# Diagonal products, a later value step and a slotted memory branch in a hybrid attention layer

## The chip, the cores and the metric

The kernel runs on 8 cores of one Trainium2 chip. Each core computes one batch element (2048 tokens, width 1024) with its own copy of the same program and exchanges nothing with the others. The metric is the device time in microseconds of the slowest core. The profile is that of one execution, taken on the slowest core (core 4).

## What is computed

One layer: half a SwiGLU feed-forward, a mixer of three branches, half a second feed-forward, a closing norm. The change touches two branches of the mixer. Cut from the reference:

```python
def _diff_attention(q, k, v, lam):            # 8 heads, two score maps r each, head 64, values 128
    for i in range(S // Q_BLOCK):             # blocks of 128 queries, keys up to their end
        s = einsum('bhrqd,bhrkd->bhrqk', q[..., q0:q1, :], k[..., :q1, :]) * scale
        mask = chunk_id[q0:q1, None] >= chunk_id[None, :q1]      # chunks of 64 tokens
        p = softmax(where(mask, s, -inf))
        a = p[:, :, 0] - lam * p[:, :, 1]
        outs.append(einsum('bhqk,bhkd->bhqd', a, v[:, :, :q1]))

def _mem_attention(q, k, v):                  # 4 heads of 256 into 256 memory tokens
    p = softmax(einsum('bshd,bmhd->bhsm', q, k) / sqrt(256))
    return einsum('bhsm,bmhd->bshd', p, v)

mk, mv = split(_rms(mem, mem_norm) @ mem_w_kv, 2)
mq = _rms(mq, mem_q_norm);  mk = _rms(mk, mem_k_norm)            # per head of 256
merged = g0 * ret_out + g1 * diff_out + g2 * (mo @ mem_w_o)      # g = sigmoid(gates + b)
x = x + merged @ w_out
```

After the differential attention each row is divided by its root mean square over the head's 128 values and scaled.

## The kernel before

The program is written engine by engine with semaphores; every engine runs its stream in program order. TensorE's stages in order: first feed-forward, retention, `apply` 1 (out projections and gate of retention), differential attention, `apply` 2, memory branch, `apply` 3, w_out, second feed-forward. A barrier of four engines (TensorE, ScalarE, VectorE, SyncE) stands between the mixer's stages; GpSimd goes through without one. In the profile `apply` 2 is the second of the three passes at L568 and L574.

**Weights** go through four slots of 1 MB in a fixed rotation (`plan_loads`). GpSimd issues each load in its own stream (`load`, L548) once the slot's former weights have been used, so a load stands behind GpSimd's arithmetic ahead of it. `app_w` is one eighth of a pass's weights (512 KB), `mem_kv` and `mem_q` are 1 MB each.

**Differential attention** (`diff_pe`, `diff_act`, `diff_dve`, `diff_pool`). A head has 8 query blocks of 256 in the order 3, 4, 2, 5, 1, 6, 0, 7; block qb has qb+1 steps, each over 256 keys, the last of them diagonal: 36 steps a head, 288 in all, 64 of them diagonal. Head 0 is projected ahead; after that, groups C of nine steps (r = 0 to 8) carry the next head's projections beside them (`beside`), through group 27, and groups 28 to 31 (the last head's steps) have none. Step s: `beside`; `scores(s+2)` (L1246, K 64); `values(s)` (L1272, L1273, L1275) from P, which ScalarE wrote with exp (L1360) into one of three buffers `PT`. A value product has 130 columns: 128 values and a column of ones, the sum. In a diagonal step the masked quarter is left out by splitting the product: L1272 (64 queries, all 128 keys) and L1273 (64 queries, 64 keys). Two PSUM banks (4 and 5) hold the sums of a block; VectorE's `end_difference` (L1442 to L1450) makes of them the difference, and only then (`d_ev`) may the next block's first values start. GpSimd squares it (L1537), VectorE reduces it (L1455, L1457), GpSimd takes the power -1/2 (L1545), VectorE scales (L1465), TensorE turns (L1227) and ScalarE copies the results of two blocks (L1345), once a group. The projected keys and queries: ScalarE copies (L1332), VectorE rotates (L1396 to L1398), GpSimd squares (L1522), VectorE reduces (L1405 to L1409), GpSimd power (L1529), VectorE scales (L1416), TensorE turns (L1216), VectorE copies (L1422).

**Apply** (`apply_pe`, `apply_act`, `apply_dve`): 32 units, each 8 gate products and 8 branch products of 512 columns; ScalarE's sigmoid (L586), VectorE's product (L597) and sum (L610).

**Memory branch** (`mem_pe` and others), all after the barrier that ends `apply` 2: SyncE loads the memory rows, 2 x 128; norm and transpose (L1589); keys and values (L1604) into one bank (ps[1]), with norm, gain and transpose (L1611) of keys. Then for each half (two heads): 16 query tiles, each projected (L1627), squared on ScalarE (L1708), reduced on VectorE (L1757, L1759), sqrt on ScalarE (L1716), reciprocal, norm and gain on VectorE (L1761, L1765, L1770), turned (L1644) and copied (L1720). Then 8 attention units of 512 queries: scores (L1658), exp (L1728), values (L1666) and sums (L1669), ln and exp for the reciprocal (L1733, L1735), VectorE's two products (L1791). Projection and attention don't overlap.

Of the kernel before, what the change touches and what calls it, by code (L numbers as in the profile page):

```python
# [14 lines left out]
S = 2048  # L15
# [11 lines left out]
COL_FFN1, COL_MIX, COL_FFN2, COL_MEMN, COL_BG, COL_SUBLN, COL_DQG = 0, 8, 16, 24, 32, 56, 57  # L27
NCOLS = 59
# [13 lines left out]
def _prep_weights(inp):  # L42
# [70 lines left out]
    def rest_gain(g):  # L113
# [7 lines left out]
        rest_gain(inp["diff_q_norm"][0]), rest_gain(inp["diff_k_norm"][0]),  # L121
    ]
# [432 lines left out]
def apply_pe(pe, K, a):  # L555
    for dc in range(8):
# [4 lines left out]
        for tb in range(NB):  # L561
# [14 lines left out]
            ins.then_inc(K.a_br, 1)  # L576


def apply_act(act, K, a):
    for u in range(32):  # L580
        n = 32 * (a - 1) + u
        bcol = COL_BG + (a - 1) * 8 + u // 4
        act.wait_ge(K.a_gate, n + 1)
        if u >= 2:
            act.wait_ge(K.a_t, n - 1)
        act.activation(K.SGa[u % 2], K.ps[2 + u % 2], AF.Sigmoid, bias=K.cols[:, bcol:bcol + 1]).then_inc(K.a_sig, 1)  # L586
        if a == 1:
            dtab_act(act, K, u)


def apply_dve(dve, K, a):
# [10 lines left out]
    for u in range(32):  # L602
# [11 lines left out]
        elif u >= 1:  # L614
            second(u - 1)
    if a > 1:
        second(31)
# [536 lines left out]
DENDS = {NSTEP * h + e: 8 * h + n for h in range(8) for n, e in enumerate(DBLOCK_END)}  # L1154


def diff_pe(pe, K):
# [92 lines left out]
    def values(s_):  # L1250
# [6 lines left out]
        pe.wait_ge(K.d_exp, s_ + 1)  # L1257
        if j == 0 and b > 0:

            pe.wait_ge(K.d_ev, b)  # L1260
        for r_ in range(2):
            for kt in range(2):
                for qt in range(2):
# [3 lines left out]
                    out, pt, v = ps[4 + r_][:, qt * 130:qt * 130 + 130], K.PT[s_ % 3][:, r_, c:c + 128], K.VTd[h % 2][:, 2 * j + kt, :]  # L1267

                    first = j == 0 and kt == 0 and qt == 0
                    if diag and kt == qt:  # L1270

                        pe.matmul(out[64:128], pt[:, 64:128], v, start=first, stop=True, skip_group_check=True)  # L1272
                        ins = pe.matmul(out[0:64], pt[0:64, 0:64], v[0:64], start=first, stop=True, skip_group_check=True)  # L1273
                    else:
                        ins = pe.matmul(out, pt, v, start=first, stop=False, skip_group_check=True)  # L1275
# [21 lines left out]
    def beside(s_):  # L1297
# [4 lines left out]
        if r == 2 and 1 <= C <= 28:  # L1302
# [6 lines left out]
        if r == 8 and ahead:  # L1309
            turn(2 * C + 8)  # L1310

    done = 0
    for s_ in range(8 * NSTEP):

        first = DSTEPS[s_ % NSTEP][1] == 0
        while done <= s_ + first:
# [4 lines left out]
        values(s_)  # L1321
# [3 lines left out]
def diff_act(act, K):  # L1325
# [22 lines left out]
    act.wait_ge(K.d_gain, 2)  # L1348
    for c in range(4):
# [3 lines left out]
    for s_ in range(8 * NSTEP):  # L1353
# [6 lines left out]
        act.activation(K.PT[s_ % 3][:, :, 0:n], K.ps2[s_ % 2][:, :, 0:n], AF.Exp, scale=0.125).then_inc(K.d_exp, 1)  # L1360
        if r == 2 and C < 28:
# [10 lines left out]
def diff_dve(dve, K):  # L1372
# [27 lines left out]
    def mean_squares(p):  # L1400
# [4 lines left out]
        dve.reduce_sum(ms(p), K.SQ[p % 2].rearrange("p (g d) -> p g d", g=8), AX.X).then_inc(K.d_red, 1)  # L1405
# [24 lines left out]
    def end_small(b):  # L1430
        o = 48 + 8 * (b % 2)
        return K.small[:, o:o + 2], K.small[:, o + 2:o + 4], K.small[:, o + 6:o + 8]

    def end_difference(b):
        L1, EL, MS = end_small(b)
        o0, o1 = (ps[4 + r_][:, 0:260].rearrange("p (q d) -> p q d", q=2) for r_ in range(2))
# [4 lines left out]
        A = K.A[b % 2].rearrange("p (q d) -> p q d", q=2)  # L1441
        dd.on(dve.reciprocal(L1, o1[:, :, 128]))  # L1442
        dve.tensor_scalar(EL, o0[:, :, 128], EPS ** 0.5, None, ALU.mult).then_inc(K.d_el, 1)
        dve.wait_ge(dd.sem, dd.n)
        for qt in range(2):
            dd.on(dve.tensor_scalar(A[:, qt, :], o1[:, qt, 0:128], o0[:, qt, 128:129], L1[:, qt:qt + 1], ALU.mult, ALU.mult))
        dve.wait_ge(dd.sem, dd.n)
        dve.scalar_tensor_tensor(A, A, NL, o0[:, :, 0:128], ALU.mult, ALU.add).then_inc(K.d_ev, 1)  # L1448
        dve.wait_ge(K.d_el, b + 1)
        dd.on(dve.tensor_tensor(EL, EL, EL, ALU.mult))  # L1450

    def end_mean(b):
        L1, EL, MS = end_small(b)
        dve.wait_ge(K.d_esq, b + 1)
        dd.on(dve.reduce_sum(MS, K.ASQ.rearrange("p (q d) -> p q d", q=2), AX.X))  # L1455
        dve.wait_ge(dd.sem, dd.n)
        dve.scalar_tensor_tensor(MS, MS, 1.0 / 128.0, EL, ALU.mult, ALU.add).then_inc(K.d_fms, 1)  # L1457

    def end_scale(b):
        L1, EL, MS = end_small(b)  # L1460
        C, half = divmod(b, 2)
        dve.wait_ge(K.d_fpow, b + 1)
        if C >= 2:
            dve.wait_ge(K.d_otr, C - 1)
        dve.tensor_tensor(K.AB[C % 2][:, half * 256:half * 256 + 256].rearrange("p (q d) -> p q d", q=2),  # L1465
                          K.A[b % 2].rearrange("p (q d) -> p q d", q=2), MS.to_broadcast([128, 2, 128]),
# [4 lines left out]
    dve.memset(K.small[:, 40:41], 1.0)  # L1471
    dve.tensor_tensor(K.small[:, 41:42], K.cols[:, COL_DQG:COL_DQG + 1], K.cols[:, COL_DQG + 1:COL_DQG + 2],
# [13 lines left out]
    for s_ in range(8 * NSTEP + 5):  # L1486
        C, r = divmod(s_, 9)
        if s_ - 1 in DENDS:
            end_difference(DENDS[s_ - 1])

        if r == 0 and 1 <= C <= 28:
            copy_turned(2 * C + 6)
        if r == 1 and 1 <= C <= 28:
            scale(2 * C + 7)
        if r == 3:
            if 1 <= C <= 28:
                copy_turned(2 * C + 7)
            if C < 28:
                rotate_parts(2 * C + 8)
        if r == 4 and C < 28:  # L1500
            mean_squares(2 * C + 8)
        if r == 6 and C < 28:
            scale(2 * C + 8)
            rotate_parts(2 * C + 9)
        if r == 7 and C < 28:
            mean_squares(2 * C + 9)
        if s_ - 3 in DENDS:
            end_mean(DENDS[s_ - 3])
        if s_ - 5 in DENDS:
            end_scale(DENDS[s_ - 5])  # L1510

# [652 lines left out]
```

## Time and profile before

| | us |
|---|---|
| median of 3 runs (lowest, highest) | 2975.94 (2914.27, 2976.92) |
| profiled execution | 2916.42 |
| its span, slowest core (core 4) | 2914.7 |
| spans of the 8 cores | 2897.6 to 2914.7 |
| mean granted TensorE clock, 8 cores | 0.943 to 0.954 |

The span runs from the first to the last instruction; the execution's time has 1.7 us around it. The granted clock is the share of full speed that TensorE was given. Busy times of matmuls contain the pipeline's end of each, so two products can overlap; the distance of their starts is the cost of one in a row of them.

### The profile page before, as it was taken

How to read it: one execution, taken by the hardware profiler on the slowest of the kernel's cores; microseconds unless marked ns; L12 is line 12 of the kernel's file. 1: busy time of each engine (PE TensorE's matmuls, PEld its weight loads, DVE VectorE, ACT ScalarE, POOL GpSimd, SP SyncE). 2: the span in 40 equal slices, each digit the busy share in tenths (PEclk: the TensorE clock that was granted, in tenths of full speed). 3: DMA queues.
4: the chain of work that ended last, by engine and by line, in shares of the span. 5: the costliest groups of instructions: out<-in, count | busy, mean ns of one | idle time of the engine just before them, and what ended most of it. 6: DMA issues, size and time to landing. Idle time of an engine off the chain costs nothing.

```text
span 2914.7 us, 46491 instructions; the slowest of 8 cores (2897.6 to 2914.7 us)
## 1 busy us (share of the span) xinstructions
PE 2566.0 (88%) x15473; PEld 1300.3 (45%) x15664; DVE 1387.0 (48%) x2781; ACT 965.8 (33%) x1515; POOL 443.0 (15%) x605
## 2 busy tenths in 40 slices
PE   3999999799999989979999998894566999999996
PEld 1444444344444434466666665441222444444442
DVE  1454445555656531166666664332543344343436
ACT  3211111534444431135555655321343233111113
POOL 1100000101111110054444442100000011000001
PEclk9999999899999989989999998896988999999998
DMA  8233310503032032210000000133000462322002
GB/s 189 42 44 47 48 26 11 149 1 44 1 44 30 1 46 42 36 20 13 13 13 9 9 9 9 15 58 65 15 1 8 101 131 51 44 44 44 8 1 116
DMA packets 87205, 116.52 MB, mean 40 GB/s; under 512 B 2880, under 2 KB 77632, under 8 KB 86976
## 3 DMA queue, kind: packets, MB, share of 16 engines
q0 software_dynamic: 76272, 76.58, 18.0%
q1 hardware_dynamic: 10704, 36.95, 3.7%
q8 instruction: 135, 2.21, 0.3%
q14 instruction: 94, 0.77, 0.1%
HBM read 173.33 MB, written 16.78 MB: 65 GB/s over the span
## 4 chain that ended last, share of the span: by engine, by line
PE 81%; DVE 7%; issue 4%; DMA 3%; ACT 3%; POOL 1%; DVEq 0%; ACTq 0%; another core or an unknown queue 0%; POOLq 0%; SPq 0%
PE ps L310 10%; PE ps L303 10%; PE ps L326 10%; PE ps L574 8%; PE ps L829 8%; PE ps L568 6%; PE ps L1275 5%; PE ps L824 4%; PE ps L1178 3%; PE ps L1246 3%; PE ps L652 2%; PE ps L1194 2%; PE ps L1272 2%; PE ps L1273 2%; DMA sb_slot<-ffn_u 2%
## 5 line engine op out<-in xcount | busy, mean ns | idle before, releaser
L368 ACT ACTIVATE sb_arena<-ps 128x512 f32<-128x512 f32 x176 | 104.8, 596 | 762.3 <-PE ps L303 762.3
L399 DVE TENSOR_TENSOR sb_arena<-sb_arena,ps 128x512 bf16<-128x512 f32 x176 | 121.0, 688 | 484.8 <-PE ps L310 476.7
L1360 ACT ACTIVATE sb_X<-ps 128x1024 bf16<-128x1024 f32 (+1 forms) x288 | 274.8, 976 | 187.8 <-PE ps L1246 186.6
L829 PE MATMUL ps<-sb_slot,sb_HT 128*128 128x512 bf16 x998 | 242.1, 382 | 16.4 <-ACT sb_arena L920 7.7
L310 PE MATMUL ps<-sb_HT,sb_slot 128*128 128x512 bf16 x883 | 214.0, 384 | 16.5 <-DMA sb_slot<-ffn_u 15.8
L326 PE MATMUL ps<-sb_slot,sb_arena 128*128 128x512 bf16 x937 | 216.5, 383 | 8.5 <-DVE sb_X L406 6.6
L406 DVE SCALAR_TENSOR_TENSOR sb_X<-ps,sb_X 128x512 f32<-128x512 f32 x288 | 193.7, 688 | 30.8 <-PE ps L326 24.7
L1275 PE MATMUL ps<-sb_X 128*128 128x130 bf16 x1920 | 180.4, 230 | 19.8 <-DVE sb_arena L1448 18.8
L303 PE MATMUL ps<-sb_HT,sb_slot 128*128 128x512 bf16 x752 | 185.3, 388 | 11.3 <-DMA sb_slot<-ffn_g 5.2
L568 PE MATMUL ps<-sb_HT,sb_slot 128*128 128x512 bf16 x750 | 183.7, 385 | 6.6 <-DVEq L181 3.2
L574 PE MATMUL ps<-sb_arena,sb_slot 128*128 128x512 bf16 x753 | 182.5, 383 | 0.8
L586 ACT ACTIVATE sb_arena<-ps,sb_cols 128x512 f32<-128x512 f32 x96 | 66.0, 687 | 292.4 <-PE ps L568 292.3
L829 PEld LDWEIGHTS ps<-sb_slot,sb_HT 128*128 128x128 bf16 x1024 | 97.5, 98 | 136.4 <-issue 28.6
L1275 PEld LDWEIGHTS ps<-sb_X 128*128 128x128 bf16 x1920 | 122.5, 101 | 77.9 <-issue 69.0
L610 DVE TENSOR_TENSOR sb_arena<-sb_arena,ps 128x512 f32<-128x512 f32 x80 | 55.0, 688 | 210.5 <-PE ps L574 210.5
L326 PEld LDWEIGHTS ps<-sb_slot,sb_arena 128*128 128x128 bf16 x960 | 93.6, 99 | 126.4 <-issue 19.7
L310 PEld LDWEIGHTS ps<-sb_HT,sb_slot 128*128 128x128 bf16 x896 | 88.7, 99 | 125.7 <-issue 22.9
L1178 PE MATMUL ps<-sb_slot,sb_HT 128*128 128x256 bf16 x1024 | 135.2, 286 | 1.2 <-SPq L181 1.2
L824 PE MATMUL ps<-sb_HT,sb_slot 128*128 128x512 bf16 x495 | 121.0, 383 | 2.4 <-issue 0.5
L326 PE MATMUL ps<-sb_arena 128*128 128x512 bf16 x436 | 106.3, 395 | 17.8 <-DVE sb_X L406 8.2
L1529 POOL TENSOR_TENSOR sb_small<-sb_small,sb_neghalf 128x8 f32<-128x8 f32 x64 | 109.9, 1717 | 73.6 <-DVE sb_small L1409 71.1
L303 PE MATMUL ps<-sb_HT,sb_arena 128*128 128x512 bf16 x501 | 120.5, 380 | 0.6
(229 smaller groups left out, 3899.6 us busy)
## 6 DMA issues: line engine op xcount, KB each, us to landing
xs<-sb_X SPq DMA_DIRECT2D x4, 2048.0 KB, 7.7
sb_slot<-app_w POOLq DMA_DIRECT2D x16, 512.0 KB, 5.4
y<-sb_X SPq DMA_DIRECT2D x16, 512.0 KB, 2.8
sb_slot<-ffn_d POOLq DMA_DIRECT2D x7, 1024.0 KB, 15.2
sb_slot<-ffn_u POOLq DMA_DIRECT2D x6, 1024.0 KB, 12.7
sb_X<-x SPq DMA_DIRECT2D x3, 2048.0 KB, 31.6
sb_slot<-app_r POOLq DMA_DIRECT2D x8, 768.0 KB, 7.8
sb_slot<-diff POOLq DMA_DIRECT2D x8, 768.0 KB, 7.5
```

The source lines that it names most:

```text
L303: ins = pe.matmul(K.ps[cnt % 2], wg[:, k, cs], K.HT[:, k, tbs], start=k == 0, stop=k == 7)
L310: ins = pe.matmul(K.ps[2 + cnt % 2], wu[:, k, cs], K.HT[:, k, tbs], start=k == 0, stop=k == 7)
L326: ins = pe.matmul(K.ps[4 + oc % 3], K.AT[b % 2][:, c, t4 * 128:(t4 + 1) * 128], wd[:, c, nh * 512:(nh + 1) * 512], start=c == 0, stop=c == ...
L399: dve.tensor_tensor(K.AT[b % 2][:, c, :], K.SG[cnt % 2], K.ps[2 + cnt % 2], ALU.mult).then_inc(K.f_mul, 1)
L406: dve.scalar_tensor_tensor(xs, K.ps[4 + oc % 3], 0.5, xs, ALU.mult, ALU.add).then_inc(K.f_add, 1)
L568: ins = pe.matmul(K.ps[2 + u % 2], wv[:, nb, k, :], K.HT[:, k, tbs], start=k == 0, stop=k == 7)
L574: ins = pe.matmul(K.ps[u % 2], wv[:, half, k, :], K.BTS[half][:, k, tbs], start=half == 0 and k == 0, stop=half == nb - 1 and k == 7)
L824: ins = pe.matmul(ps[bank], wqk[:, k, j + (0 if what == "q" else 2), :], K.HT[:, k, tbs], start=k == 0, stop=k == 7)
L829: ins = pe.matmul(ps[bank], K.HT[:, k, ts_], w[:, k, :], start=k == 0, stop=k == 7)
L1178: ins = pe.matmul(bank[:, (u % 2) * 256:(u % 2) * 256 + 256], K.HT[:, k, t * 128:(t + 1) * 128], w[:, k, 0:256], start=k == 0, stop=k == 7)
L1275: ins = pe.matmul(out, pt, v, start=first, stop=False, skip_group_check=True)
L1360: act.activation(K.PT[s_ % 3][:, :, 0:n], K.ps2[s_ % 2][:, :, 0:n], AF.Exp, scale=0.125).then_inc(K.d_exp, 1)
```

## The change

Differential attention:

- The diagonal step's value products are whole. The masked quarter of P (keys 64 to 127, queries 0 to 63 of each map and tile) is filled with zeros by a ScalarE copy after the exp (`d_msk`).
- `values(s-1)` stands behind `scores(s+2)`, where `values(s)` stood; the loop has one more step.
- At a block's end VectorE copies the two banks of sums to SBUF (`end_copy`), each copy frees its bank; the difference, the squares with their sums (`accum_out`) and the scaling work from SBUF. GpSimd's square is gone; it adds the eps term ahead of the power.
- VectorE's and GpSimd's streams are written by groups in place of steps. One buffer of squares (`SQ`) in place of two. The two turns of a group stand at r = 0 and 3 (before 8 and 2).

Memory branch:

- Rows, norm, keys and values go into the units of `apply` 2 (`mem_early_*`), with PSUM banks 4 to 7. SyncE loads the rows after barrier 3, into two buffers. Their weights lie between those of `apply` 2 in the rotation.
- The gains of query and key norm are multiplied into the turned keys. Norms use GpSimd's square and power, no sqrt or reciprocal.
- Queries: 40 slots. Slot i projects tile i, turns tile i-3, and from slot 8 on takes scores or values of one attention unit. The exp takes both key tiles at once (1024 columns).

```diff
@@ diff_pe
-        pe.wait_ge(K.d_exp, s_ + 1)
-        if j == 0 and b > 0:
-            pe.wait_ge(K.d_ev, b)
+        if diag:
+            pe.wait_ge(K.d_msk, b + 1)
+        else:
+            pe.wait_ge(K.d_exp, s_ + 1)
         for r_ in range(2):
+            if j == 0 and b > 0:
+                pe.wait_ge(K.d_ev, 2 * b - 1 + r_)
...
-                    if diag and kt == qt:
-                        pe.matmul(out[64:128], pt[:, 64:128], v, start=first, stop=True, skip_group_check=True)
-                        ins = pe.matmul(out[0:64], pt[0:64, 0:64], v[0:64], start=first, stop=True, skip_group_check=True)
-                    else:
-                        ins = pe.matmul(out, pt, v, start=first, stop=False, skip_group_check=True)
+                    ins = pe.matmul(ps[4 + r_][:, qt * 130:qt * 130 + 130], K.PT[s_ % 3][:, r_, c:c + 128],
+                                    K.VTd[h % 2][:, 2 * j + kt, :], start=j == 0 and kt == 0 and qt == 0,
+                                    stop=diag and kt == qt, skip_group_check=True)
...
-        values(s_)
+        if s_ > 0:
+            values(s_ - 1)
@@ diff_act
+        if j == qb:
+            act.wait_ge(K.d_exp, s_ + 1)
+            act.activation(K.PT[s_ % 3][64:128, :, :].rearrange("p r (k q) -> p r k q", k=2)[:, :, :, 0:64], zeros,
+                           AF.Copy).then_inc(K.d_msk, 1)
@@ diff_dve
+        for r_ in range(2):
+            dve.tensor_copy(K.EV[b % 2][r_], ps[4 + r_][:, 0:260]).then_inc(K.d_ev, 1)
...
+        for qt in range(2):
+            dd.on(dve.scalar_tensor_tensor(e0[:, qt, 0:128], e1[:, qt, 0:128], CC[:, qt:qt + 1], e0[:, qt, 0:128], ALU.mult, ALU.add))
+        dve.wait_ge(dd.sem, dd.n)
+        for qt in range(2):
+            dve.scalar_tensor_tensor(e1[:, qt, 0:128], e0[:, qt, 0:128], 1.0 / 128.0, e0[:, qt, 0:128], ALU.mult, ALU.mult,
+                                     accum_out=MS[:, qt:qt + 1]).then_inc(K.d_fms, 1)
...
+    for C in range(33):
+        c = C % 4
+        new, turned = C < 28, 1 <= C <= 28
+        if turned:
+            copy_turned(2 * C + 6)
+        if C > 0:
+            block_end(2 * C - 1)
+        if turned:
+            scale(2 * C + 7)
+        if c == 3 and C < 32:
+            block_end(2 * C)
...
@@ diff_pool
+    for C in range(33):
+        h, c = divmod(C, 4)
+        if C < 28:
+            own = square(2 * C + 8)
...
+        if C > 0:
+            own = end_power(2 * C - 1)
+        if C < 28:
+            own = power(2 * C + 8)
+            own = square(2 * C + 9)
...
@@ apply_pe (and the same in apply_act, apply_dve)
+            if a == 2:
+                mem_early_pe(pe, K, u)
@@ mem_early_pe
+    kv = {10: 0, 11: 1, 18: 2, 19: 3, 24: 4, 25: 5, 28: 6, 29: 7}
+    if u in kv:
+        mem_kv_pe(pe, K, kv[u])
+    turn = {15: 0, 16: 1, 23: 2, 24: 3}
@@ mem_pool
+    load(pool, K, ("m", "kv", 0))
+    load(pool, K, ("a", 2, 4))
+    mem_square_pool(pool, K, 0, (K.m_rs, 2))
+    mem_square_pool(pool, K, 1, (K.m_sqr, 1))
+    mem_power_pool(pool, K, 0, (K.m_sqr, 2))
+    mem_power_pool(pool, K, 1, (K.m_pow, 1))
+    load(pool, K, ("m", "kv", 1))
+    load(pool, K, ("a", 2, 5))
+    load(pool, K, ("m", "kv", 2))
...
+    mem_power_pool(pool, K, 3, (K.m_pow, 3))
+    load(pool, K, ("a", 2, 6))
...
@@ mem_pe
+    for i in range(40):
+        if i < 32:
...
+            if i >= 2:
+                pe.wait_ge(K.m_raw, 4 + i - 1)
+            for k in range(8):
+                ins = pe.matmul(ps[i % 2], K.HT[:, k, t * 128:(t + 1) * 128], wv[:, k, :], start=k == 0, stop=k == 7)
+            ins.then_inc(K.m_q, 1)
+        if 3 <= i < 35:
+            mem_turn_pe(pe, K, 4 + i - 3)
+        what, a = mem_step(i)
```

## Rows read from the trace of the kernel before

**Rows 1.** The page, chain that ended last: share of the span by engine.
```profile
PE 81%; DVE 7%; issue 4%; DMA 3%; ACT 3%; POOL 1%; DVEq 0%; ACTq 0%; another core or an unknown queue 0%; POOLq 0%; SPq 0%
```
**Rows 2.** Busy time by stretch; columns as in the first line.
```profile
core 4: us, PE busy (x) PEld busy (x) DVE busy (x) ACT busy (x) POOL busy (x), PEclk, DMA share, GB/s
1297.00:1782.00 485.00, 457.27 (x5082) 321.98 (x5081) 309.13 (x923) 285.21 (x352) 237.29 (x224) 0.96 0.07 10
1782.00:1856.00 74.00, 51.17 (x461) 31.04 (x463) 23.39 (x81) 34.66 (x39) 12.40 (x18) 0.77 0.03 6
1856.00:1971.00 115.00, 111.81 (x501) 50.34 (x509) 41.25 (x64) 23.27 (x33) 6.56 (x8) 0.98 0.31 47
1971.00:2040.00 69.00, 29.68 (x93) 11.15 (x96) 12.71 (x26) 13.66 (x24) 2.50 (x3) 0.58 0.38 68
2040.00:2098.00 58.00, 35.57 (x188) 15.23 (x188) 35.67 (x77) 20.31 (x47) 1.48 (x2) 0.97 0.07 10
2098.00:2144.00 46.00, 28.25 (x87) 9.94 (x90) 10.57 (x17) 19.76 (x36) 0.00 (x0) 0.74 0.07 12
```
**Rows 3.** Timeline from 1500 us: start, us, engine, line, instruction.
```profile
1500.40 0.24 PE L1272 MATMUL ps<-sb_X 128*64 128x130 bf16 x1
1500.57 0.24 PE L1273 MATMUL ps<-sb_X 64*64 64x130 bf16 x1
1500.62 1.02 ACT L1360 ACTIVATE sb_X<-ps 128x1024 bf16<-128x1024 f32 x1 [0.57 <-PE ps L1246]
1500.74 0.23 PE L1275 MATMUL ps<-sb_X 128*128 128x130 bf16 x1
...
1502.11 1.05 PE L1178 MATMUL ps<-sb_slot,sb_HT 128*128 128x256 bf16 x8
...
1504.66 0.39 PE L1246 MATMUL ps<-sb_X 64*128 64x256 bf16 x4
...
1504.98 0.63 PE L1275 MATMUL ps<-sb_X 128*128 128x130 bf16 x8
```
**Rows 4.** Timeline, ScalarE: its copies of results at L1345, three of 32.
```profile
1345.49 0.69 ACT L1345 ACTIVATE sb_arena<-ps,sb_small 128x512 bf16<-128x512 bf16 x1 [0.43 <-PE ps L1227]
...
1775.25 0.69 ACT L1345 ACTIVATE sb_arena<-ps,sb_small 128x512 bf16<-128x512 bf16 x1 [0.43 <-PE ps L1227]
...
1844.40 0.69 ACT L1345 ACTIVATE sb_arena<-ps,sb_small 128x512 bf16<-128x512 bf16 x1 [0.97 <-PE ps L1227]
```
**Rows 5.** Groups by line: count, busy us, mean ns, idle time before.
```profile
L1522 POOL TENSOR_TENSOR sb_slot<-sb_arena 128x512 f32<-128x512 f32 x64 | 72.4, 1131 | 66.5 <-ACT sb_arena L1332 59.1 <-POOL sb_X L1537 3.7 <-POOL sb_small L1529 1.9
L1446 DVE TENSOR_SCALAR sb_arena<-ps,sb_small 128x128 f32<-128x128 f32 x128 | 47.2, 411 | 4.0 <-DVE sb_small L1442 0.8
L1545 POOL TENSOR_TENSOR sb_small<-sb_small,sb_neghalf 128x2 f32<-128x2 f32 x64 | 46.6, 729 | 18.3 <-DVE sb_small L1457 7.4 <-POOL sb_slot L1522 5.5 <-POOL sb_small L1545 2.1
L1416 DVE TENSOR_TENSOR sb_slot<-sb_arena,sb_small 128x512 bf16<-128x512 f32 x64 | 46.5, 727 | 45.4 <-POOL sb_small L1529 45.4
L1332 ACT ACTIVATE sb_arena<-ps 128x512 f32<-128x512 f32 x64 | 38.0, 594 | 46.8 <-PE ps L1178 23.8 <-DVE sb_slot L1416 22.9
L1448 DVE SCALAR_TENSOR_TENSOR sb_arena<-sb_arena,sb_small,ps 128x256 f32<-128x256 f32 x64 | 30.8, 481 | 7.3
```
**Rows 6.** Waits from 1782 to 1856 us: total, times, longest.
```profile
PE ps L1275 <- DVE sb_arena L1448: 11.2, 7, 1.7
```
**Rows 7.** Timeline from 2060 us: projection of query tiles in the memory branch.
```profile
2062.30 0.68 DVE L1757 TENSOR_REDUCE sb_small<-sb_arena 128x2 f32<-128x512 f32 x1
...
2062.85 1.89 PE L1627 MATMUL ps<-sb_slot,sb_HT 128*128 128x512 bf16 x8
...
2066.27 1.89 PE L1627 MATMUL ps<-sb_slot,sb_HT 128*128 128x512 bf16 x8
```
**Rows 8.** Loads: count, KB each, median us from issue to landing.
```profile
sb_slot<-app_w POOLq DMA_DIRECT2D x16, 512.0 KB, 5.4
...
sb_slot<-mem_kv POOLq DMA_DIRECT2D x4, 1024.0 KB, 8.4
```
**Rows 9.** One line: count, ns at least, median, at most.
```profile
L1397 DVE TENSOR_TENSOR sb_arena<-sb_arena,sb_dmask x64: 209/213/1064, 1238.8 to 1774.3; 128x64 f32<-128x64 f32 x64
```

## What is predicted

> **What bounds the kernel now.** I read the page first: 81% of the chain that ended last is TensorE [rows 1]. A share over 2915 us hides stages with different limits, so next I read the busy time by stretch [rows 2]. In the dense passes TensorE is busy for 97% of the time and at a granted clock near 1. The changed stages are different: the differential attention's steps run at 94% busy (457 of 485 us), its last head at 69% (51 of 74 us) though it has no projections beside it, and the memory branch (1971 us to the first product of the next pass at 2252 us, 281 us) at 43 to 61%, in parts of which the first stands at a clock of 0.58. The pass between them, 1856 to 1971, is full for TensorE, while ScalarE works 23 and VectorE 41 of its 115 us.
>
> Then the timeline inside a differential group. A diagonal step's values are ten products, eight of them halves (64 columns or 64x64) that start 0.17 us apart; from the first to the next projection it takes 1.71 us [rows 3]. An ordinary step's four scores take 0.32 us from their start to that of the values, whose eight whole products are 0.63 us with 0.22 for the last one alone, so they start 0.058 us apart and take 0.46 [rows 3]. Groups of nine steps come every 17.9 us: ScalarE's copies of results 2 and 26 lie 429.8 us apart, over 24 groups, and the last four groups take 69.2 us, 17.3 each [rows 4].
>
> **Differential attention, what is removed.** There are 64 diagonal steps, two to a group. Six whole products in place of ten cost 6 x 0.058 = 0.35 us (against 1.71), so each saves 1.36 us of TensorE, a group 2.7 us. Row: two products of equal width start 0.17 us apart as soon as their tile shape changes, 0.058 when it doesn't [rows 3]. The Trainium skill ("TensorEngine Tiling (Array Packing)", Key Properties) says that a change of tiling mode drains TensorE. By that rule the saving would be all of the 0.11 us beyond streaming, by the rows the same 1.36 us; the trace agrees.
>
> The second removal: TensorE's first values of a block wait until VectorE has turned the sums into a difference (L1442 to L1448, 1.6 us, of which two are L1446 at 0.41 and one L1448 at 0.48 [rows 5]). In the last head these waits are 11.2 us in 7 [rows 6]. Now the sums are only copied out (two copies of 260 columns, priced between L1446 and L1448 at 0.45 each [rows 5]) and the values stand one step later, so a step of 0.8 us covers the first copy.
>
> **What it adds.** ScalarE gets 64 zero fills of 256 columns: between 0.2 us (nothing but start-up) and the 0.59 us of the 512-column L1332; from the 1.02 us of 1024 columns and that row, 0.83 ns a column, I take 0.38 [rows 3, 5]. ScalarE is busy 285 of 485 us [rows 2], so two fills and their own-engine waits, about 1.1 us a group, have room, but the exponential behind each fill comes later, and scores two steps on wait for it. The third PT buffer is now read a step later, so the exponential of step s+2 waits for the values of s-1, which stand behind its own scores: a loop of 1.02 + 0.32 + 0.46 and two hops of 0.25, 2.3 us for two steps. TensorE's own work for two steps is 1.6 us plus what stands beside; only in the last head can this loop be the limit.
>
> VectorE gets more: per block end 0.9 of copies, 0.3 small, two combinations (0.35 each) and two squares with sum (0.37 each), the scaling 0.42, about 3.4 us where it was 2.6. VectorE was busy 309 of 485 us, 11.4 a group [rows 2]; it becomes 13.0. GpSimd loses the square of 256 columns and gains a small addition.
>
> **The group after.** TensorE's parts are 3.9 (keys and queries) + 2.0 (values) + 1.0 (turns) + 9 x 0.32 + 7 x 0.46 + 2 x 0.35 = 13.7 us; with the clock at 0.96 [rows 2] 14.2. VectorE's 13.0 with about 1.5 us of waits on GpSimd, in a fixed order, gives 14.5. Two orders that hang together do not reach the larger floor; I take 15.4, so (17.9 - 15.4) x 28 = 70 us. Bounds: 14.2 (104 us) and 17.9, nothing. The last four groups: nine steps of 1.2 to 1.5 us by the loop above, 12.3 a group, 20 us. Sum **-90**.
>
> **The pass with gate 2.** Moved into it are the memory rows' norm, 64 key and value products and 32 transposes. Eight products of 512 columns take 1.89 us, of which a single one would be 0.38 [rows 7], so in a row 1.73; 64 are 13.8; six groups of transposes 2.6. Everything on ScalarE, VectorE and GpSimd lies beside units of 3.5 us (115 / 32, with the start) in which they are mostly idle, so I cost it at nothing; uncovered it would be some 25 us, about 30 operations of 0.7 to 1.1. The loads do count: GpSimd issues app_w 6 only behind the power for key rows 3. VectorE reaches that at the end of unit 22: two operations of 0.69, the mean 0.84, two hops, power 0.70 [rows 5, 7] make 3.4 us, and the load needs 5.4 [rows 8], 8.8 in all, where TensorE wants the slot after unit 23, 3.8 us. Cost 5. Key load 1 has 8.4 us [rows 8] and three units: covered. SP's two loads of the memory rows now hold ScalarE back at unit 0: 1 us; bounds 0 and 7. Sum **+22**, bounds 16 and 32.
>
> **The memory branch.** Of now 281 us, a query tile takes 3.42 us, in which TensorE works 2.1 and waits for the chain of VectorE and ScalarE [rows 7], twice 16 tiles; eight attention units fill the 46 us from 2098 on, 5.7 each with one P buffer and nothing beside [rows 2], 16 of them. The rest, 69 us, is the branch's start [rows 2]: rows' norm, keys and values, with loads one behind another. That start leaves. What is left is 40 slots: a slot is a projection 1.73, a turn 0.38 and half the time scores 0.86 or sums and values 1.29, so 3.2 us of TensorE. The cycle that may be longer is VectorE scale 0.69, reduce 0.68, mean 0.17, GpSimd power 0.70, three hops: 2.8 us; a square of 1.05 on GpSimd lies beside it [rows 5, 7]. I take 3.3 for the 27 slots with attention, 3.0 for the first eight, 2.5 for five last ones without projection (12), then ln, exp, two products on VectorE (3.3), starting and closing (4): 89 + 24 + 12 + 7 = 132. Bounds: 118 (TensorE's 3.2 and 2.1) and 219 (below). Sum **-149**.
>
> A row speaks against it: VectorE's L1397 takes 0.21 us, but 1.06 at most, where a GpSimd square runs at the same time [rows 9]. The new squares and combinations read two SBUF tensors and meet such squares too. The Trainium skill ("GPSIMD Engine Reference", 1. Specifications) says that GpSimd shares its SBUF interfaces with VectorE where that has two SBUF inputs. The row agrees in this one operation.
>
> **Sum.** 2914.7 - 90 + 22 - 149 = 2697.7 us of span; with the 1.7 us between the span and the profiled execution's 2916.4 us it is 2699. The median of the runs shown is 2975.9, 2.0% above that execution, the fastest 2914.3. Were the median to lie as far above again, it would be 2754; the range includes it.
>
> **Rivals.**
> - VectorE paces both stages. For it: 13.0 of 15.4 us, in-order waits, the row of 1.06 us. Against: half its idle time now is waiting for TensorE. Each block end and each p then costs 1 us more: a group 17.0 (-25), last head -15, a slot 3.9 (34 x 0.6 = +20, so -129), pass +22: -147, 2769 us.
> - TensorE's floor is reached: -104 - 25 + 18 - 163 = -274, 2642 us. For it: the order has been laid out slot by slot, and in the present steps only 6% is idle.
> - The clock does not come back in the slots. Stretches of the branch with TensorE 43 and 61% busy stood at 0.58 and 0.74, one more with 61% at 0.97 [rows 2]. The slots' products are 32 x (1.73 + 0.38) + 16 x 2.15 = 102 us; at the lower level of 1.2 GHz they are 204, with 15 at the ends 219: -62, in all -130, 2786 us. Against: slots of 3.2 of 3.3 us are as dense as the passes at 0.98.
> - The change doesn't do what it says in the attention and ends slower. The mechanism is one: VectorE's order no longer follows the steps, and each block end waits for a product while turns and scales that TensorE waits for stand behind it. Its price per group is one such round, 3.4 + 0.7 + 0.7 us and hops, 5 us, on 17.9: it decides above 21.9 us a group ((149 - 22) / 32 = 4.0 more), where all else is eaten. With 5 us in each of 32 groups it is +160 + 22 - 149 = +33: 2949 us. Against: copies come first in a block end.
>
> **Chances.** Forecast 0.54, VectorE paces 0.22, floor 0.13, clock 0.07, slower 0.04. The likeliest gives 2699. Without the slower case 0.96 are left; the range goes from the floor to a little over the clock's case, 2640 to 2795, since the parts can miss by some 10 us each beside the cases. Faster by over 2% (below 2858, 0.98 of 2916; 2% is about what a measurement of this kernel tells from no change) has 0.95: 0.96 less a hundredth for a tail; within 2% 0.03, slower 0.02, halves of the last case and the tail.
>
> **What would show it.** In the profile after: no 64-wide products but the scores; a group of 15.4 us; VectorE near 13 us of it; no wait of first values over 1 us; one idle stretch of 5 us ahead of the pass's app_w 6; 132 us between the passes, a clock over 0.9 in it. Wrong would be: a wait for VectorE ahead of turns or first values in each group, slots near 4 us, or a low clock with full slots.

## The result and the profile after

| | before | after |
|---|---|---|
| median of runs | 2945.11 us (4 runs) | 2716.38 us (4 runs) |
| lowest, highest | 2911.82, 2976.92 | 2714.37, 2734.09 |
| profiled execution, its span | 2916.42, 2914.7 | 2714.37, 2712.8 |
| ratio after to before | | 0.934, 95% interval 0.927 to 0.941 |

Two of the four runs of before were slowed on part of the chip and raise its median; the ratio leaves such runs out. The change made the kernel faster by 6.6%. Forecast were 2699 us, in a range of 2640 to 2795.

The page after, chain that ended last, by engine, answers to [rows 1]:
```profile
PE 78%; DVE 10%; issue 5%; DMA 4%; ACT 2%; POOL 2%; DVEq 0%; ACTq 0%; POOLq 0%; SPq 0%
```
VectorE's share of the chain has risen. The stretches after, in the order of [rows 2]: the steps beside projections, the last head, the pass, the first slots of the memory branch, its middle, its end.
```profile
core 4: us, PE busy (x) PEld busy (x) DVE busy (x) ACT busy (x) POOL busy (x), PEclk, DMA share, GB/s
1280.00:1732.00 452.00, 392.22 (x4968) 289.34 (x4967) 327.93 (x1156) 317.02 (x414) 233.91 (x226) 0.98 0.08 13
1732.00:1786.00 54.00, 41.61 (x472) 26.07 (x469) 25.79 (x111) 41.08 (x51) 11.69 (x21) 0.87 0.07 11
1794.00:1933.00 139.00, 130.58 (x605) 58.62 (x603) 49.93 (x84) 31.31 (x47) 18.47 (x23) 0.95 0.44 72
1933.00:1958.00 25.00, 19.14 (x103) 8.60 (x103) 12.41 (x23) 9.12 (x16) 16.62 (x16) 1.00 0.14 22
1958.00:2038.00 80.00, 76.02 (x417) 35.73 (x415) 60.88 (x102) 56.09 (x90) 44.77 (x52) 0.98 0.09 14
2038.00:2054.00 16.00, 9.91 (x37) 3.77 (x38) 3.87 (x6) 7.18 (x10) 0.00 (x0) 0.90 0.00 1
```
The memory branch's middle is now as dense as a pass (76 of 80 us, clock 0.98). The attention's steps have become shorter and less dense, 87% busy for 94%. Where the stages begin, TensorE, timeline after (first scores, pass, memory slots, next pass):
```profile
1274.07 1.04 PE L1252 MATMUL ps<-sb_X 64*128 64x256 bf16 x8 [1.05 <-DVE sb_X L1435]
...
1792.54 3.57 PE L569 MATMUL ps<-sb_HT,sb_slot 128*128 128x512 bf16 x8 [1.07 <-ACTq L182]
...
1935.62 7.07 PE L1828 MATMUL ps<-sb_slot,sb_HT 128*128 128x512 bf16 x32 [2.60 <-SPq L182]
...
2050.18 2.87 PE L569 MATMUL ps<-sb_HT,sb_slot 128*128 128x512 bf16 x8 [2.36 <-DVEq L182]
```
Against the same places of before (1277.5, 1855.7 and 2251.7 us):

| stage | before | after | difference | forecast |
|---|---|---|---|---|
| attention, first scores to the pass | 578.2 | 518.5 | -59.8 | -90 |
| pass with gate 2, to its last product's end | 112.6 | 140.5 | +27.9 | +22 |
| memory branch, to the next pass | 283.3 | 117.2 | -166.1 | -149 |
| all else | | | -3.8 | 0 |
| span | 2914.7 | 2712.8 | -201.9 | -217 |

ScalarE's copies of results 2, 26 and 30, timeline after, answer to [rows 4]:
```profile
1336.51 0.69 ACT L1351 ACTIVATE sb_arena<-ps,sb_small 128x512 bf16<-128x512 bf16 x1
...
1730.00 0.69 ACT L1351 ACTIVATE sb_arena<-ps,sb_small 128x512 bf16<-128x512 bf16 x1 [0.60 <-PE ps L1233]
...
1782.38 0.69 ACT L1351 ACTIVATE sb_arena<-ps,sb_small 128x512 bf16<-128x512 bf16 x1 [0.21 <-PE ps L1233]
```
A group takes 393.5 / 24 = 16.4 us (before 17.9, forecast 15.4), one of the last head 13.1 (17.3, 12.3). What TensorE waited for from 1280 to 1732 us, waits after: total, times, longest.
```profile
PE ps L1222 <- DVE sb_slot L1429: 35.5, 27, 2.0
PE ps L1233 <- DVE sb_slot L1483: 20.7, 19, 2.2
PE ps L1252 <- ACT sb_X L1368: 2.6, 7, 0.4
```
These are the turn of keys and queries at r = 3 (L1222, for VectorE's scaling L1429) and the turn of results at r = 6 (L1233, for the scaling L1483). First values wait for nothing in this stretch. In the last head they wait for the copies L1456 2.7 us in 5, 1.7 at most, where it was 11.2 in 7 for the difference [rows 6]. A group from r = 0 on, timeline after:
```profile
1472.75 0.52 PE L1277 MATMUL ps<-sb_X 128*128 128x130 bf16 x6
...
1473.10 1.03 PE L1184 MATMUL ps<-sb_slot,sb_HT 128*128 128x256 bf16 x8
...
1473.44 0.43 DVE L1456 COPY sb_X<-ps 128x260 f32<-128x260 f32 x1 [0.15 <-PE ps L1277]
...
1474.99 1.40 DVE L1470 SCALAR_TENSOR_TENSOR sb_X<-sb_slot,sb_small,sb_X 128x128 f32<-128x128 f32 x2
...
1475.09 1.15 POOL L1553 TENSOR_TENSOR sb_slot<-sb_arena 128x512 f32<-128x512 f32 x1 [2.00 <-ACT sb_arena L1338]
...
1476.93 0.68 DVE L1429 TENSOR_TENSOR sb_slot<-sb_arena,sb_small 128x512 bf16<-128x512 f32 x1
...
1477.87 0.38 PE L1222 MATMUL ps<-sb_ident,sb_slot 128*128 128x128 bf16 x4 [1.13 <-DVE sb_slot L1429]
```
The six whole products of a diagonal step take 0.35 us to the next projection, where ten took 1.71 [rows 3]. The scaling L1429 stands behind a whole block end, 1473.44 to 1476.93, in which two combinations (L1470) take 1.40 us because a GpSimd square runs beside them; the turn waits for it.

### The profile page after: what moved, and what is told of

Its sections match the earlier page's. It is cut to its first block, busy times and chain, and to the rows that moved or that the text cites. A ratio compares the mean times of both kernels' runs of the same rounds, so it can differ in the third digit from the quotient of the medians.

```text
span 2712.8 us, 46464 instructions; the slowest of 8 cores (2696.2 to 2712.8 us)
## 1 busy us (share of the span) xinstructions
PE 2455.7 (91%) x15408; PEld 1247.3 (46%) x15408; DVE 1379.6 (51%) x2971; ACT 980.6 (36%) x1518; POOL 502.6 (19%) x681
## 4 chain that ended last, share of the span: by engine, by line
PE 78%; DVE 10%; issue 5%; DMA 4%; ACT 2%; POOL 2%; DVEq 0%; ACTq 0%; POOLq 0%; SPq 0%
PE ps L304 11%; PE ps L311 11%; PE ps L327 11%; PE ps L836 8%; PE ps L575 8%; PE ps L569 6%; PE ps L831 4%; PE ps L1277 3%; PE ps L659 2%; PE ps L1200 2%; PE ps L1252 2%; DMA sb_slot<-ffn_u 2%; PE ps L1828 2%; PE ps L1184 1%; DVE sb_X L1470 1%
## 5 line engine op out<-in xcount | busy, mean ns | idle before, releaser
L836 PE MATMUL ps<-sb_slot,sb_HT 128*128 128x512 bf16 x1024 | 244.5, 383 | 14.6 <-ACT sb_arena L927 7.7
L311 PE MATMUL ps<-sb_HT,sb_slot 128*128 128x512 bf16 x896 | 216.0, 385 | 13.7 <-DMA sb_slot<-ffn_u 13.7
L304 PE MATMUL ps<-sb_HT,sb_slot 128*128 128x512 bf16 x768 | 190.0, 392 | 11.7 <-DMA sb_slot<-ffn_g 6.8
L569 PE MATMUL ps<-sb_HT,sb_slot 128*128 128x512 bf16 x768 | 187.5, 388 | 11.9 <-DMA sb_slot<-app_w 7.5
L1277 PEld LDWEIGHTS ps<-sb_X 128*128 128x128 bf16 x2176 | 128.6, 99 | 64.0 <-issue 63.6
L311 PEld LDWEIGHTS ps<-sb_HT,sb_slot 128*128 128x128 bf16 x896 | 88.8, 99 | 124.2 <-issue 21.9
L304 PEld LDWEIGHTS ps<-sb_HT,sb_slot 128*128 128x128 bf16 x768 | 76.2, 100 | 104.9 <-issue 21.4
L569 PEld LDWEIGHTS ps<-sb_HT,sb_slot 128*128 128x128 bf16 x768 | 75.7, 99 | 104.7 <-issue 18.7
L831 PE MATMUL ps<-sb_HT,sb_slot 128*128 128x512 bf16 x512 | 122.7, 384 | 1.1 <-DVE sb_X L997 0.5
```

What stands on the lines that cost most here:

```text
L304: ins = pe.matmul(K.ps[cnt % 2], wg[:, k, cs], K.HT[:, k, tbs], start=k == 0, stop=k == 7)
L311: ins = pe.matmul(K.ps[2 + cnt % 2], wu[:, k, cs], K.HT[:, k, tbs], start=k == 0, stop=k == 7)
L569: ins = pe.matmul(K.ps[2 + u % 2], wv[:, nb, k, :], K.HT[:, k, tbs], start=k == 0, stop=k == 7)
L831: ins = pe.matmul(ps[bank], wqk[:, k, j + (0 if what == "q" else 2), :], K.HT[:, k, tbs], start=k == 0, stop=k == 7)
L836: ins = pe.matmul(ps[bank], K.HT[:, k, ts_], w[:, k, :], start=k == 0, stop=k == 7)
L1277: ins = pe.matmul(ps[4 + r_][:, qt * 130:qt * 130 + 130], K.PT[s_ % 3][:, r_, c:c + 128], K.VTd[h % 2][:, 2 * j + kt, :], start=j == 0 and ...
```

## Experiments

Times of each kernel are its profiled span on the slowest core; group and last head as above. "Ahead" is the time up to the first scores, "attention" and "pass" are the first two stages of the table above, on the same core.

| | span | ahead | attention | pass | group | last head | ratio to before, interval |
|---|---|---|---|---|---|---|---|
| before | 2914.7 | 1277.5 | 578.2 | 112.6 | 17.91 | 17.29 | |
| after | 2712.8 | 1274.1 | 518.5 | 140.5 | 16.40 | 13.10 | 0.934, 0.927 to 0.941 |
| e1 memory half only | 2773.7 | 1272.8 | 581.4 | 136.8 | 17.92 | 18.13 | 0.958, 0.947 to 0.970 |
| e2 products split again | 2776.9 | 1275.1 | 581.4 | 139.1 | 18.19 | 16.49 | 0.953, 0.948 to 0.957 |
| e3 values of step s | 2716.3 | 1275.9 | 520.1 | 139.3 | 16.69 | 11.49 | 0.933, 0.930 to 0.936 |
| e4 scaling first | 2719.4 | 1277.3 | 521.0 | 139.8 | 16.63 | 12.32 | 0.932, 0.927 to 0.936 |
| e5 and results' turn later | 2690.4 | 1277.5 | 491.8 | 139.9 | 15.57 | 12.20 | 0.922, 0.916 to 0.929 |
| e6 square on ScalarE | 2687.7 | 1268.4 | 497.4 | 141.1 | 15.65 | 12.87 | 0.922, 0.915 to 0.930 |
| e7 no fill | 2715.3 | 1278.5 | 518.5 | 137.3 | 16.50 | 12.64 | 0.931, 0.923 to 0.940 |
| e8 load first | 2708.3 | 1278.0 | 518.3 | 131.0 | 16.39 | 13.11 | 0.928, 0.920 to 0.937 |
| e9 = e5 + e6 + e8 | 2691.6 | 1268.3 | 511.3 | 129.3 | 16.23 | 12.17 | 0.922, 0.917 to 0.927 |
| e10 = e5 + e8 | 2682.2 | 1279.6 | 491.8 | 129.5 | 15.57 | 12.20 | 0.922, 0.915 to 0.929 |
| e11 results' turn later only | 2724.7 | 1279.0 | 526.1 | 139.5 | 16.69 | 12.97 | 0.935, 0.930 to 0.940 |
| e12 = e9, values of step s | 2700.5 | 1263.5 | 525.2 | 130.1 | 16.84 | 11.57 | 0.926, 0.921 to 0.931 |

The intervals reach 0.3 to 1.2% to each side, 8 to 34 us, so most experiments can't be told from one another by them. Smaller differences are read from the stages, groups and waits of one execution. "Ahead", which no experiment touches, differs by up to 16 us between the rows, so a small difference of spans is not by itself a gain; the stages tell more. A group is the same to 0.06 us on all eight cores of the changed kernel's execution and to 0.01 us in e5; in e4 it is 16.38 to 16.63 us.

**e1, one half alone.** `diff_pe`, `diff_act`, `diff_dve` and `diff_pool` and their buffers are those of before, the rest is changed.

> The memory branch and the pass ahead as changed, the differential attention as before. Theory A (the two halves add up): the time is that of the changed kernel, 2716 us, plus what its trace shows as the gain of the attention's steps, 578.2 - 518.5 = 60 us: 2776 us. Rival (part of the gain in the attention was only made possible, or taken back, by the other half, through the loads that GpSimd issues or through the clock): more than 15 us off that sum, so under 2761 or over 2791 us.

Measured 2773.7, 61 us above the changed kernel: the halves add up. The last head's 18.13 us, for 17.29, belong to a granted clock of 0.72 on that core, for 0.80; five of e1's eight cores have 17.3. What made up the memory half's gain was not taken apart: no run has only its moved start, or only its slots, and their shares are read from the traces alone.

**e2, the products split again.**
```diff
-                    ins = pe.matmul(ps[4 + r_][:, qt * 130:qt * 130 + 130], K.PT[s_ % 3][:, r_, c:c + 128],
-                                    K.VTd[h % 2][:, 2 * j + kt, :], start=j == 0 and kt == 0 and qt == 0,
-                                    stop=diag and kt == qt, skip_group_check=True)
...
+                    if diag and kt == qt:
+                        pe.matmul(out[64:128], pt[:, 64:128], v, start=first, stop=True, skip_group_check=True)
+                        ins = pe.matmul(out[0:64], pt[0:64, 0:64], v[0:64], start=first, stop=True, skip_group_check=True)
+                    else:
+                        ins = pe.matmul(out, pt, v, start=first, stop=False, skip_group_check=True)
```


> The changed kernel with the diagonal products split in halves again; fill, copies and order stay. Theory A (a group is TensorE's 14.2 us plus some 2.1 us of waits for turns that stand behind VectorE's block end): 1.36 us more in each of 64 diagonal steps is 87 us, of which those waits take back up to 2.1 us in 27 groups, 57 us: 30 to 45 us slower, about 2753 us, and the waits for turns get smaller. Rival B (TensorE's products alone set the pace): all of it comes back, +80 to 87 us, about 2800 us. Rival C (ScalarE's loop exp, scores, values, exp sets the pace): the halves lie in that loop, +60 us or more, and the waits for turns stay.

64 us slower, more than theory A expected and less than rival B. The turns' waits over the same 452 us of e2:
```profile
PE ps L1233 <- DVE sb_slot L1487: 15.6, 18, 2.1
PE ps L1222 <- DVE sb_slot L1433: 15.6, 18, 1.3
```
They fell from 56.2 to 31.2 us, so 25 of the 87 us of added TensorE time went into them, and 62 came through. This is A's mechanism with another size; the size would fit C as well, but C had the waits stay, and they fell. More telling is that e2 (all of the attention's change but the whole products) stands where e1 (none of it) stands, 581.4 us of attention in both: copies, later values and the new order together brought nothing that these stages show. The other way round, whole products in the order of before, was not run, so it is open whether the products need the rest of the change.

**e3, the values of step s.**
```diff
-    for s_ in range(8 * NSTEP + 1):
...
+    for s_ in range(8 * NSTEP):
...
-        if s_ > 0:
-            values(s_ - 1)
+        values(s_)
```


> The changed kernel with the values of step s in the place of those of s-1, as before; whole products, fill and copies stay. Theory A (the later values hide a block end's first copy and the fill): each of 64 block ends shows a wait of 0.6 to 1.0 us ahead of the next block's first values, and each diagonal step one of about 0.6 us for the fill: +40 to +70 us, about 2770 us. Rival C (the later values cost more than they hide, since the exponential of step s+2 waits for the values of s-1): 0 to -20 us, about 2705 us.

Neither came: 3.5 us slower. TensorE's waits in e3:
```profile
PE ps L1277 <- DVE sb_arena L1455: 25.9, 18, 3.3
PE ps L1222 <- DVE sb_slot L1428: 12.2, 14, 1.1
PE ps L1233 <- DVE sb_slot L1482: 11.7, 14, 1.6
```
First values wait 25.9 us for copies, as A says, but turns wait 32 us less. The group is 0.29 us longer (8 us in 28), the last head's 1.61 shorter (6 us in 4). Busy time by stretch on the slowest core, columns as above: e3 over the groups and over its last head.
```profile
1280.00:1732.00 452.00, 394.23 (x4869) 287.20 (x4867) 321.27 (x1134) 307.67 (x408) 230.14 (x223) 0.96 0.08 12
1739.94:1785.91 45.97, 35.76 (x475) 23.21 (x472) 26.29 (x112) 39.18 (x49) 12.76 (x21) 1.00 0.09 13
```
By them TensorE idles as long in a group as in the changed kernel (2.1 us for 2.2) and is busy longer (14.6 for 14.2), at a granted clock of 0.96 for 0.98. In the last head the clock is 1.00 for 0.87, and most of the 1.61 us is busy time (8.9 for 10.3); the waits for exp, 5.8 us for 5.2, did not fall. So both differences are mostly the clock's. That the loop through the third buffer of P costs anything in the last head is not shown.

**e4 and e5, VectorE's and TensorE's order.**
```diff
@@ diff_dve (e4, e5)
-            block_end(2 * C - 1)
+            end_copy(2 * C - 1)
         if turned:
             scale(2 * C + 7)
+        if C > 0:
+            end_mean(2 * C - 1)
@@ diff_pe, behind the value projections (e5, e11; ScalarE's copy_results at r == 7 too)
-        if r == 6 and 1 <= C < 32:
+        if r == 7 and 1 <= C < 32:
             turn_results(C - 1)
```


> One move in VectorE's order: the scaling of keys and queries 2C+7 stands between the two copies of block end 2C-1 and its arithmetic, so the turn at r = 3 no longer waits behind 2 us of block end. Theory A (waits for turns that stand behind VectorE's block end are what the group lost): the wait of the turn at r = 3 goes, 20 to 30 us faster, about 2690 us, a group of 15.5 us. Rival C (ScalarE's loop): no change, 2710 to 2720 us, the time goes into waits for the exponential.

> e4_scale_first, and the turn of results stands behind the value projections at r = 7 in place of ahead of them at r = 6 (ScalarE's copy of it too). In e4 the wait of the turn at r = 3 went from 35.5 us to none, the one of the results' turn from 20.7 to 37.6 us and the time stayed. Theory A (only TensorE's order stands against VectorE's, a turn placed behind its data costs nothing): the results' wait falls to under 10 us and the time by 20 to 30 us, about 2690 us. Rival D (VectorE with GpSimd is a chain of about 16.4 us a group by itself, so every wait that goes from one place comes at the next): 2710 to 2725 us, waits in a third place, a group of 16.3 us or more.

In e4 the wait of 35.5 us at L1222 is gone, but 25 us of it came back at the results' turn and at the first values:
```profile
PE ps L1233 <- DVE sb_slot L1483: 37.6, 26, 2.5
PE ps L1277 <- DVE sb_arena L1456: 8.4, 7, 1.4
PE ps L1252 <- ACT sb_X L1368: 2.9, 8, 0.4
```
and the span stayed. A's 20 to 30 us for e4 were wrong: in large part one turn's wait had covered the other's. The remaining 10 us went to the clock. Stretches of e4 and of e5, columns as above:
```profile
1280.00:1732.00 452.00, 401.88 (x4891) 301.07 (x4890) 318.11 (x1127) 314.49 (x410) 222.34 (x222) 0.94 0.08 12
1280.00:1732.00 452.00, 405.95 (x5186) 298.40 (x5185) 336.55 (x1205) 334.34 (x438) 233.08 (x236) 1.00 0.09 14
```
A group of e4 has 1.8 us of idle time in place of 2.2, but 14.8 us busy in place of 14.2, at 0.94 for 0.98. Its cores idle equally long and differ by the clock: 16.38 us a group at 0.96, 16.63 at 0.94. Why the clock was lower in e4 is not shown. With both moved (e5) no turn waits:
```profile
PE ps L1252 <- ACT sb_X L1368: 26.5, 41, 0.9
PE ps L1277 <- DVE sb_arena L1456: 12.3, 16, 1.8
PE ps L1184 <- ACT sb_X L1343: 4.7, 26, 0.2
```
22 us faster, a group of 15.57 us on all eight cores, as A expected; the attention is 26.7 us shorter. Of the 0.83 us a group 0.6 are idle time and 0.2 busy time, at a clock of 1.00. Rival D, a VectorE chain of 16.4 us a group by itself, falls.

**e6, the square on ScalarE.**
```diff
@@ diff_act, behind the copy to RAW (diff_pool without square)
+        act.wait_ge(K.d_raw, p + 1)
+        if p >= 1:
+            act.wait_ge(K.d_red, p)
+        act.activation(K.SQ, K.RAW[p % 2], AF.Square).then_inc(K.d_sqr, 1)
```


> The changed kernel with the square of keys and queries on ScalarE (from its SBUF copy, 512 columns, about 0.63 us) in place of GpSimd's 1.28 us. Rival D (the chain of VectorE and GpSimd sets the group): VectorE's waits for the square (21.7 us) and its slow operations beside it (L1470 at 1.4 us in place of 0.61) go, the group falls by 1.0 to 1.5 us, 25 to 40 us faster, about 2685 us. Theory A (order alone): the waits for turns stay as they are, no change within 10 us. Rival C (ScalarE's loop): 1.4 us more on ScalarE a group, 20 to 40 us slower.

25 us faster, D's number, of which 21 lie in the attention and 6 ahead of it. A's expectation, no change, missed. L1470, groups by line over 452 us, after and in e6 (there L1474): busy us, mean ns, idle before.
```profile
L1470 DVE SCALAR_TENSOR_TENSOR sb_X<-sb_slot,sb_small,sb_X 128x128 f32<-128x128 f32 x54 | 30.5, 606 | 1.5 <-DVE sb_small L1466 0.4
```
```profile
L1474 DVE SCALAR_TENSOR_TENSOR sb_X<-sb_slot,sb_small,sb_X 128x128 f32<-128x128 f32 x58 | 17.9, 349 | 1.6 <-DVE sb_small L1470 0.4
```
The changed kernel itself shows the same: on the other buffer, `sb_arena`, where no square runs beside it, the pair takes 0.61 or 0.62 us each time. VectorE's wait for the square (21.7 us) is gone too, and the turns' waits are 40.0 us in place of 56.2. So the time a turn waits for can be shortened at its source as well; e5 and e6 both gain, in different ways.

**e7, without the fill.** It leaves out the mask of the diagonal blocks, so its result is not that of the layer.
```diff
@@ diff_pe
-        if diag:
-            pe.wait_ge(K.d_msk, b + 1)
-        else:
-            pe.wait_ge(K.d_exp, s_ + 1)
+        pe.wait_ge(K.d_exp, s_ + 1)
@@ diff_act
-        if j == qb:
...
-            act.wait_ge(K.d_exp, s_ + 1)
-            act.activation(K.PT[s_ % 3][64:128, :, :].rearrange("p r (k q) -> p r k q", k=2)[:, :, :, 0:64], zeros,
-                           AF.Copy).then_inc(K.d_msk, 1)
```


> The changed kernel without the zero fill of the masked quarter, so the diagonal products take in masked keys; all else as it is. The fill is 64 x 0.41 us and a wait of ScalarE on itself before it (0.2 us). Theories A and D (ScalarE is not on the path but in the last head): 5 us faster or less, the last head's groups 0.5 us shorter. Rival C (ScalarE's loop): 64 x 0.6, 30 to 40 us faster, 2680 us.

The attention takes 518.5 us with and without the fill (514 us on cores of e7 with a clock of 1.00): C falls, and the fill, 0.41 us each, costs next to nothing. The last head's groups are 0.46 us shorter, as A and D expected, at a clock of 0.93 for 0.87.

**e8, the load first.**
```diff
     load(pool, K, ("m", "kv", 2))
+    load(pool, K, ("a", 2, 6))
     mem_square_pool(pool, K, 2, (K.m_pow, 2))
```


> The changed kernel with GpSimd's load of app_w 6 ahead of the squares and powers of key rows 2 and 3, not behind them; nothing else. All theories of the attention: no difference there. If the 7.5 us in which TensorE waits for app_w 6 in the pass are all due to the place of the load in GpSimd's order: the wait goes and the time falls by 7 us, 2709 us. Rival (the four slots' rotation or the queue's bandwidth holds the load): the wait moves to key and value weights 2 or 3 behind it, 0 to 3 us.

The place in the changed kernel, timeline after:
```profile
1886.96 1.03 POOL L1755 TENSOR_TENSOR sb_small<-sb_small,sb_neghalf 128x2 f32<-128x2 f32 x1 [2.74 <-DVE sb_small L1699]
1887.96 0.84 POOL L549 DMA_DIRECT2D sb_slot<-app_w  x1
```
```profile
1887.70 0.39 PE L1635 MATMUL ps<-sb_ident,sb_X 128*128 128x128 bf16 x4
1895.56 3.57 PE L569 MATMUL ps<-sb_HT,sb_slot 128*128 128x512 bf16 x8 [7.47 <-DMA sb_slot<-app_w]
```
In e8 this wait is gone and the one for key and value weights is 1.5 us where it was 1.0. The pass is 9.5 us shorter, more than the wait; the span shows only 4.5 us of it, since the stages ahead took 3.9 us longer in that execution. What came on top of the wait is the clock behind it, changed kernel, busy time by stretch:
```profile
1895.50:1899.50 4.00, 3.94 (x10) 1.46 (x11) 0.00 (x0) 0.22 (x1) 0.00 (x0) 0.50 1.24 207
```
Before the wait, from 1880 to 1887 us, TensorE was busy throughout at 1.00, and e8, without the wait, stays at 1.00 in this place.

**e9 to e12, combinations.**

> The three moves that gained, together: e5 (scale first, results' turn later: 26 us by the profiled spans' attention stage), e6 (square on ScalarE, about 28 us), e8 (load first, 7 us). If the first two take away the same waits, e5 leaves 44 us of TensorE's waits in 27 groups, of which e6 can take back few, and adds 1.4 us a group to ScalarE: 2675 to 2690 us. If they add up: 2650 us.

> e5 and e8 together, the square on GpSimd as in the changed kernel. They touch different stages, so they add up: 2716 - 26 - 7 = 2683 us. If e9 is not faster than this one, ScalarE has become the limit of a group once the square stands on it.

> The changed kernel with only the results' turn at r = 7, VectorE's order as it is. Theory A (both turns must stand behind their data; one of two waits is enough to hold the group): the results' wait (20.7 us) goes, the one at r = 3 stays at 35 us or grows; 0 to 15 us faster, 2705 us. Rival (the place of the results' turn alone was what mattered, e4's move did nothing): as e5, 2692 us.

> e9 with the values of step s in place of those of s-1, as in e3, where it changed nothing, since waits for copies (26 us) took the place of waits for turns. With the turns' waits gone, the theory of the hidden first copy expects the difference now: 10 to 30 us slower than e9 in the groups, some 6 us faster in the last head, in all 5 to 25 us slower. Rival (the later step never mattered for the time): as e9 within 5 us.

e10 has the lowest span, 2682.2 us, 30.6 below the changed kernel, as expected: e5's attention, 491.8 us, and a pass as short as e8's. e9 is not faster: a group is longer than with e5 or e6 alone, 16.23 us, and of the 27 and 21 us that they took from the attention, together 7 are left. Its waits tell where it went:
```profile
PE ps L1252 <- ACT sb_X L1372: 47.2, 55, 2.0
PE ps L1184 <- ACT sb_X L1347: 4.8, 26, 0.2
```
Scores wait for exp 47.2 us where it was 26.5 in e5 and 4.5 in e6: ScalarE, 346 us busy of 450, is the one that TensorE now waits for. It was not short of time, but its exps stand in order behind other work. Of ScalarE's idle time in e9:
```profile
ACT sb_arena L1355 <- PE ps L1233: 36.2, 27, 2.7
ACT sb_slot L1342 <- DVE sb_small L1422: 25.7, 21, 2.2
```
The first is the copy of results, which waits for the later turn (e5's part, 42.6 us there), the second the square, which waits until VectorE has reduced the one before (e6's part, 20.9 us there). That these two together make the exps late is read from the waits; no run tests it alone. e11 shows that e4's move is needed: with the results' turn alone, the wait at r = 3 stays (33.8 us), scores wait 22.6 us for exp, and the kernel is 12 us slower, where 0 to 15 us faster were expected. e12 is 9 us behind e9, a group 0.6 us longer, of which 0.4 are busy time at a somewhat lower clock (0.98 for 0.99) and 0.2 idle time. So the later values seem to be worth something once turns don't wait, but how much is theirs and how much the clock's is open.

## Why the prediction was right, and where it missed

- The direction and the order of the terms were right: the memory branch gives most, the pass takes 22 to 28 us back. The total gain was 202 us of span where 217 were forecast. In part that is luck: the attention gave 30 us less than forecast, which the memory branch's 17 us more half covered.
- **The step that missed** is the group after, 15.4 us. Measured were 16.4; in 28 groups that is 42 us in place of 70. TensorE's 14.2 us came out: 392.2 us busy of 452 are 14.2 a group. That it came out so exactly is luck as well: the parts sum to 13.7 us, the clock was 0.98 and not 0.96, and at a clock of 1.00 the group still has 14.0 busy (e5). What was mis-sized is the idle time on top, put at 1.2 us and measured as 2.2. Nearly all of it is two waits for turns, 56.2 of 59.8 us. The sign of being wrong that the prediction named, a wait for VectorE ahead of turns in each group, is there, 27 times. VectorE's load was put too high, 13.0 for 11.9 us (327.9 of 452), in part by a slip: the listed parts of a block end sum to 3.1 us, not 3.4. So a sum of busy time would not have found the waits. It was place: the scaling behind a block end, the results' turn a step too early. e5 moved both and gave 15.57 us.
- The whole products were priced at 1.36 us a step and are that in the timeline. By e2 nothing is left of the attention's gain without them. Of the second removal, the wait for the difference, 11.2 us in the last head became 2.7, one wait of 1.7 us above the 1 us said. In the groups it brought nothing that e2 shows.
- The last head: 13.1 for 12.3 us. The forecast took the loop over P as the limit there. The runs point to the clock: 0.87 in the changed kernel's last head, 12.2 us in e5 at 0.97 and 11.5 in e3 at 1.00; TensorE's waits for exp are 5 to 6 us in all, with the loop or without.
- The fill at 0.38 us is 0.41, and next to free (e7).
- The pass: +27.9 for +22. The late load was named with its place; the wait was 7.5 for 5 us, since 7.6 us passed from the issue to the first product, for 5.4. Behind it TensorE ran the next eight products in 3.57 us, not 1.89, and the eight after them in 2.79, at a clock that started from 0.50. That is 2.5 us more for the clock and 2.5 for the wait, 5 of the 6 us missed; the prediction had no term for the first.
- The memory branch: 117 us for 132, just below the lower bound given (118). Slots with attention took 3.1 us for 3.3, the first ones 2.65 for 3.0, all ends less. The cycle over VectorE and GpSimd did not hold TensorE, as the row of 76 of 80 us shows.
- Of the rivals, VectorE as a pace over both stages was half right in the attention (its order, not its load; a group of 16.4 us lies between the forecast's 15.4 and its 17.0) and wrong in the slots; the clock's did not come, with 0.98 to 1.00 in full slots; the slower one did not come.

## What to carry to other kernels

Where two in-order engines feed each other, adding up busy time gives only the floor; for each wait of the bounding engine, list what stands ahead of the releasing instruction in the other engine's stream, and count it. Two waits one behind another must be moved together: taking away one alone (e4, e11) gained nothing, both gained 27 us of the stage. Two remedies for one wait need not add up when both put waits into the stream of a third engine (e9). And before a difference of a few us is put down to an order, look at the granted clock of the stretch and at the stages that the edit did not touch.

## What the runs showed of the hardware

- Products of 130 columns started 0.17 us apart where the tile shape changed from one to the next, 0.058 us where it stayed [rows 3]. In 64 diagonal steps the eight half products cost 64 us of kernel time by e2.
- A GpSimd operation of 1.15 us on SBUF more than doubled two VectorE operations beside it, 1.40 us for the two, 0.61 without it; the mean of those in question fell from 606 to 349 ns once the square had left GpSimd (e6). The Trainium skill ("GPSIMD Engine Reference", 1. Specifications) says that both share the SBUF interfaces when VectorE has two SBUF inputs. The runs agree.
- After 7.5 us of waiting for a load, TensorE's next eight products of 512 columns took 3.57 us at a granted clock of 0.50 (1.2 of 2.4 GHz), where they take 1.89 at 1.00. With the slower ones behind them this stall cost 2.5 us more than its own length; e8, without it, stayed at 1.00.
- With equal idle time, a group took 16.38 us on cores of e4 with a clock of 0.96 and 16.63 on one with 0.94.
